# Attention values with V as the stationary operand and the turned weights moving

## The edit

Each block's V high and low parts, side by side, become the stationary operand (128x128), and the turned weights move, 128 columns for each of the high and the low part. A block of keys then takes two products in place of three, and their sum is a head's output turned, with the two halves of V in partitions 0 to 63 and 64 to 127. ScalarE copies it to SBUF (`pv_copy`), and a float32 product with two stacked identities (`halfsum`) adds the halves and turns the head back to token-major (`token_major`). The turned output has columns of its own in bank 7. The modulation products of an iteration now all stand before the value products. The sum, norm and turn of a tile's output are placed later in the next tile, and TensorE waits for them later.

```diff
-        tiny = sb("tiny", [P, 44])
+        tiny = sb("tiny", [P, 44 + DV])
...
+        halfsum = tiny[:, 44:44 + DV]
+
+
+        pv_head, o_cols = PS[:, 7, 0:P], PS[:, 7, 256:512]
+        headT = SW[:, 0:512].rearrange("p (h c) -> p h c", h=HA)
...
-        ADA_COL = 7 * 512 + HA * DV
-
-        ADA_STEPS = ({(0, 0): (0,), (1, 0): (1,), (3, 0): (2,)},
-                     {(0, 0): (0,), (1, 0): (1,), (2, 1): (2,), (3, 0): (3,)})
+        ADA_COL = 7 * 512 + P
+
+        ADA_STEPS = ({0: (0,), 1: (1,), 3: (2,)}, {0: (0,), 1: (1,), 2: (2,), 3: (3,)})
...
-                    pe.wait_ge(s("wt_lo"), NG * n + (p + 1))
-                    if p == 0 and h == 0 and not (isinstance(r, int) and r == 0):
-
-                        pe.wait_ge(s("o_sum"), r)
+                    pe.wait_ge(s("wt"), NG * n + (p + 1))
                     for i in range(m):
-                        for q, (x, v) in enumerate(((0, 0), (0, 1), (1, 0))):
-                            last = mm(PS[:, 7, h * DV:(h + 1) * DV], WTb(h, p)[:, x, i * P:(i + 1) * P],
-                                      Vst[:, k0 + i, h, v, :],
-                                      start=(k0 + i == 0 and q == 0), stop=(p == NG - 1 and i == m - 1 and q == 2))
+                        for x in range(2):
+
+                            last = mm(pv_head, Vst[:, k0 + i, h, :, :].rearrange("p x e -> p (x e)"),
+                                      WTb(h, p)[:, x, i * P:(i + 1) * P],
+                                      start=(k0 + i + x == 0), stop=(p == NG - 1 and i == m - 1 and x == 1))
                     last.then_inc(s("pv"), 1)
 
-                def modulation(r, h, place):
+                def token_major(r):
+
+                    pe.wait_ge(s("pv_out"), 4 * r + HA)
+                    for h in range(HA):
+                        last = mm(o_cols[:, h * DV:(h + 1) * DV], headT[:, h, :], halfsum, start=True, stop=True)
+                    last.then_inc(S["o_ps"], 1)
+
+                def modulation(r, h):
 
                     if run != "l":
                         return
-                    for i in ADA_STEPS[l].get((h, place), ()):
+                    for i in ADA_STEPS[l].get(h, ()):
                         j = i % ADA_SLOTS[l]
                         pe.wait_ge(ring_landed[j], 16 * (l + 1) * r + (LAT // P * 16 * l + 16 * (i // ADA_SLOTS[l] + 1)))
                         for k in range(KD):
...
 
                 def turn_out(r):
 
-                    pe.wait_ge(s("o_norm"), r + 1)
-
-                    pe.wait_ge(s("wt_lo"), NG * (4 * r + 5) if not (isinstance(r, int) and r == nt - 1) else NG * 4 * nt)
+                    pe.wait_ge(S["o_norm"], r + (done + 1))
                     for j in range(2):
-                        last = nc.tensor.transpose(PS[:, 6, j * P:(j + 1) * P],
+                        last = nc.tensor.transpose(o_cols[:, j * P:(j + 1) * P],
                                                    AO[:, 2, :, :].rearrange("p h e -> p (h e)")[:, j * P:(j + 1) * P],
                                                    ident[:, :])
-                    last.then_inc(s("ot_ps"), 1)
+                    last.then_inc(S["ot_ps"], 1)
...
                         if two:
                             for p in range(1, NG):
                                 turn(*back(r, h, 2), p)
-                        modulation(r, h, 0)
                         scores(r, h, 1)
                         if h == 2 and not first:
+                            token_major(r - 1)
+                        if h == 3 and not first:
+
+                            pe.wait_ge(s("pv_out"), 4 * r + 1)
                             turn_out(r - 1)
-
-                            pe.wait_ge(s("ot_done"), r)
                         if h or not first:
                             turn(*back(r, h, 1), 0)
                         if h < HA - 1 or not last:
                             scores(*((r, h + 1) if h < HA - 1 else (r + 1, 0)), 0)
+                        if h > 2 or not first:
+
+                            pe.wait_ge(s("pv_out"), 4 * r + (h - 2))
+                        if h == 2 and not first:
+                            pe.wait_ge(S["o_sum"], r + done)
+                        if h == 3 and not first:
+                            pe.wait_ge(S["ot_done"], r + done)
+                        modulation(r, h)
                         if two:
                             for p in range(NG):
                                 values(*back(r, h, 2), p)
-                        modulation(r, h, 1)
 
                 scores(0, 0, 0)
                 tile(0, first=True)
...
                         turn(nt - 1, h, 0)
                     for p in range(1, NG):
                         turn(nt - 1, h, p)
+                    pe.wait_ge(s("pv_out"), 4 * nt - HA + h)
                     for p in range(NG):
                         values(nt - 1, h, p)
+                token_major(nt - 1)
...
+                def pv_copy(r, h):
+                    act.wait_ge(s("pv"), NG * (4 * r + h + 1))
+                    if not (isinstance(r, int) and r == 0):
+
+                        act.wait_ge(S["o_ps"], r + done)
+                    A(headT[:, h, :], pv_head, ACT.Copy).then_inc(s("pv_out"), 1)
+
                 def out_hi(r):
-                    act.wait_ge(s("ot_ps"), r + 1)
-                    A(hlr(Y, 2, 0, (t_first + r) * P, P), PS[:, 6, 0:256].rearrange("p (j t) -> p j t", j=2),
-                      ACT.Copy, scale=sm(l, "g_sub")).then_inc(s("ot_hi"), 1)
+                    act.wait_ge(S["ot_ps"], r + (done + 1))
+                    A(hlr(Y, 2, 0, (t_first + r) * P, P), o_cols.rearrange("p (j t) -> p j t", j=2),
+                      ACT.Copy, scale=sm(l, "g_sub")).then_inc(S["ot_hi"], 1)
 
                 def tile(r, first=False):
                     for h in range(HA):
+                        if h == 3 or not first:
+                            pv_copy(*back(r, h, 3))
                         if h >= 2 or not first:
                             for p in range(1, NG):
-                                wt_hi(*back(r, h, 2), p)
+                                wt_copy(*back(r, h, 2), p)
                         exps(r, h, 0)
-                        if h == 2 and not first:
+                        if h == 3 and not first:
                             out_hi(r - 1)
                         if h or not first:
-                            wt_hi(*back(r, h, 1), 0)
+                            wt_copy(*back(r, h, 1), 0)
                         exps(r, h, 1)
 
                 tile(0, first=True)
                 with act.Fori(1, nt) as r:
                     tile(r)
+                pv_copy(nt - 1, 1)
                 for p in range(1, NG):
-                    wt_hi(nt - 1, HA - 2, p)
+                    wt_copy(nt - 1, HA - 2, p)
+                pv_copy(nt - 1, 2)
                 for p in range(NG):
-                    wt_hi(nt - 1, HA - 1, p)
+                    wt_copy(nt - 1, HA - 1, p)
+                pv_copy(nt - 1, 3)
                 out_hi(nt - 1)
 
 
...
-                    dve.wait_ge(s("pv"), NG * (4 * r + 4))
-                    TT(AO[:, 0, :, :], PS[:, 7, 0:256].rearrange("p (h e) -> p h e", h=HA),
-                       rinv[:, :].rearrange("p (h e) -> p h e", e=1).to_broadcast([P, HA, DV]), ALU.mult).then_inc(s("o_sum"), 1)
-                    dve.wait_ge(s("o_sum"), r + 1)
+                    dve.wait_ge(S["o_ps"], r + (done + 1))
+                    TT(AO[:, 0, :, :], o_cols.rearrange("p (h e) -> p h e", h=HA),
...
-                        if h == 2 and not first:
+                        if h == 3 and not first:
                             out_norm(r - 1)
                         if h or not first:
                             combine(*back(r, h, 1))
                         if h == 2 and not first:
+                            out_sum(r - 1)
+                        if h == 3 and not first:
                             out_lo(r - 1)
                         maxima(r, h, 1)
                         if h or not first:
                             wt_lo(*back(r, h, 1), 0)
-                        if h == 1 and not first:
-                            out_sum(r - 1)
...
+            TT(halfsum, ident[:, 0:DV], ident[:, DV:P], ALU.add)
```

## The program it belongs to

```python
def _diff_attend(q, k, v, lam):
    s = jnp.einsum('bhcqd,bhckd->bhcqk', q, k, preferred_element_type=jnp.float32) * (A_DQK ** -0.5)
    p = jax.nn.softmax(s, axis=-1)
    w = p[:, :, 0] - lam * p[:, :, 1]
    return jnp.einsum('bhqk,bhkd->bhqd', w.astype(v.dtype), v)

def _diff_head_out(o, g, lam_init):
    b, h, t, dv = o.shape
    o = _rms_norm(o.transpose(0, 2, 1, 3), g, eps=1e-5) * (1.0 - lam_init)
    return o.reshape(b, t, h * dv)
```

## Baseline

| | before |
|---|---|
| median of three runs | 3705.28 us |
| profiled execution, span | 3709.1 us |
| PE busy | 3221.3 us (87%) |
| DVE busy | 1846.1 us (50%) |
| ACT busy | 1045.0 us (28%) |
| L664, the value products, PE | 115.1 us, 1968 products |
| L650, the turning, PE | 146.9 us, 656 products |
| granted TensorE clock, 2700 to 2800 us | 0.68 |

### One profiled run, no edit

The page is one execution under the profiler, slowest core; times in us unless marked ns, Lnnn a source line. Parts: engine busy times, 40 slices in busy tenths (PEclk is TensorE's granted clock), DMA queues, the critical chain, the costliest instruction groups (busy, mean ns, idle before and its releaser), DMA issues.

```text
span 3709.1 us, 45803 instructions
## 1 busy us (share of the span) xinstructions
PE 3221.3 (87%) x17774; PEld 1859.2 (50%) x17774; DVE 1846.1 (50%) x2565; ACT 1045.0 (28%) x1514; POOL 301.9 (8%) x208
## 2 busy tenths in 40 slices
PE   6798778777889999999999489679787899999997
PEld 6344544566454665555545234445666444444443
DVE  1794745788447211222225595746776364122235
ACT  2311213444344111111113311214444353111122
POOL 2400000000121000000002230000000210000001
PEclk8999669566889999999999699778666999999998
DMA  4110010011112321111111100011111222111112
GB/s 182 48 41 17 6 36 35 35 45 45 50 53 89 115 91 63 40 36 44 40 51 63 56 35 35 6 42 46 57 57 40 80 90 103 51 50 47 51 57 102
DMA packets 59451, 206.87 MB, mean 56 GB/s; under 512 B 7360, under 2 KB 8384, under 8 KB 59328
## 3 DMA queue, kind: packets, MB, share of 16 engines
q1 hardware_dynamic: 58176, 199.89, 15.1%
q10 hardware_dynamic: 1152, 5.24, 0.4%
HBM read 200.91 MB, written 4.19 MB: 55 GB/s over the span
## 4 chain that ended last, share of the span: by engine, by line
PE 54%; issue 26%; DVE 13%; ACT 5%; POOL 1%; DMA 0%; SPq 0%; POOLq 0%; DVEq 0%; ACTq 0%
PE PS L555 49%; DVE R L1578 4%; DVE wlo L1317 2%; PE PS L740 1%; ACT X L1031 1%; ACT R L1029 1%; DVE R L1395 1%; PE PS L613 1%; DVE R L1382 1%; ACT whi L984 1%; POOL st L1945 1%; PE PS L796 1%; DVE R L1700 1%; PE PS L586 1%; DVE X L1674 0%
## 5 line engine op out<-in xcount | busy, mean ns | idle before, releaser
L555 PE MATMUL PS<-R,whi 128*128 128x512 f16 (+1 forms) x7808 | 2131.5, 360 | 121.8 <-DVE wlo L1317 50.1
L555 PE MATMUL PS<-R,wlo 128*128 128x512 f16 (+1 forms) x3904 | 1404.7, 360 | 0.0
L555 PEld LDWEIGHTS PS<-R,whi 128*128 128x128 f16 x7808 | 765.8, 99 | 902.8 <-issue 68.7
L1317 DVE SCALAR_TENSOR_TENSOR wlo<-stage,whi 128x1024 f16<-128x1024 f32 (+1 forms) x260 | 332.0, 1277 | 513.5 <-ACT whi L984 495.7
L555 PEld LDWEIGHTS PS<-R,wlo 128*128 128x128 f16 x3904 | 385.2, 99 | 382.2 <-issue 17.8
L984 ACT ACTIVATE whi<-stage 128x1024 f16<-128x1024 f32 (+1 forms) x260 | 268.7, 1034 | 183.5 <-PE PS L555 133.6
L1876 POOL TENSOR_TENSOR X<-X 128x512 f32<-128x512 f32 (+2 forms) x105 | 154.6, 1475 | 1755.7 <-ACT X L1248 1611.2
L1578 DVE SCALAR_TENSOR_TENSOR R<-X,small,R 128x1024 f32<-128x1024 f32 (+1 forms) x180 | 219.1, 1267 | 1.8
L1816 DVE SCALAR_TENSOR_TENSOR X<-X,PS 128x512 f32<-128x512 f32 (+3 forms) x60 | 62.0, 1034 | 305.6 <-PE PS L555 305.5
L650 PE MATMUL PS<-ident,R 128*128 128x128 f32 x656 | 146.9, 374 | 74.1 <-DVE R L1440 46.9
L1811 DVE SCALAR_TENSOR_TENSOR X<-X,PS 128x512 f32<-128x512 f32 (+3 forms) x60 | 62.1, 1035 | 297.5 <-ACT X L1265 297.5
(11 more groups left out here) (183 smaller groups left out, 2517.6 us busy)
## 6 DMA issues: line engine op xcount, KB each, us to landing
stage<-in_w_gu SPq DMA_DIRECT2D x120, 512.0 KB, 3.4
X<-in_w_ada SPq DMA_DIRECT2D x60, 512.0 KB, 3.5
stage<-in_w_down SPq DMA_DIRECT2D x48, 512.0 KB, 3.5
stage<-in_w_in SPq DMA_DIRECT2D x44, 512.0 KB, 3.5
stage<-in_w_out SPq DMA_DIRECT2D x32, 512.0 KB, 3.5
T<-in_w_ada SPq DMA_DIRECT2D x20, 512.0 KB, 3.5
R<-in_w_ada SPq DMA_DIRECT2D x16, 512.0 KB, 10.4
stage<-in_w_down SPq DMA_DIRECT2D x16, 384.0 KB, 2.9
```

The source lines that it names most:

```text
L555: last = mm(slot(j, t0, t1)[:, c0 - t0:c1 - t0], w[:, j, k, :], row, start=(k == 0 and q == 0), stop=(k == K - 1 and q == 2))
L1317: STT(wlo[:, j, 0:K, :], stage[:, j, 0:K, :], WS, whi[:, j, 0:K, :], ALU.mult, ALU.subtract).then_inc(S["w_lo"], 1)
```

## A guess before measuring

The prediction took a per-head loop through all engines, 8.3 us, to bound latent attention; with modulation 9.5 us. Eight tiles per layer give +24 us and the stretches' ends some 3, hence 3731 us, range 3704 to 3765.

## Timing with the edit

Slower: a run takes 4.0% more time than it did.

The kernel after takes 3860.29 us (median of four runs, 3856.88 to 3862.43) against 3708.51 us before: a ratio of 1.0402, with a 95% interval of 1.0386 to 1.0418. The forecast was 3731 us, at most 3765. It stood 26 us above the three runs known then (3705.28 us); the loss is 152 us.

What follows compares the result with a forecast made beforehand.

Steps and rivals of the forecast that it cites:

- the tiles: Latent attention, eight tiles in each layer: +0.9 us per tile in layer 1, +2.1 in layer 0, +24 us in all.
- the ends: Ends of the three attention stretches: copies and small products there add some 3 us.
- What sets the pace: Latent attention: no engine is full; a loop through all engines, once per head, 8.3 us, sets the pace.
- The modulation enters the loop: Latent attention: modulation products, mostly filling slack before, would stand ahead of the next turning, putting 1.84 us into the loop.
- Its price: Modulation products ahead of the values: 1.85 us added to the loop of a head with modulation.
- The values: Value products: 2560 columns in place of 1920, about 2.3 us or 1.3 us; 0.45 us saved per head with modulation.
- the fast case: Value products at the high clock, about 1.3 us by columns, chosen because the modulation before them lets the clock rise.
- The sum: Loop of a head with modulation: 8.3 + 1.85 - 0.45 - 0.2 (faster turning) = 9.5 us.
- The slack that was left behind: Between turning and second scores: modulation products, 1.84 us, mostly fill slack; PE still idles 1.33 us afterwards.
- The way to the other side: Scores and turning: shorter idle keeps the clock high, tiles some 0.6 us shorter, about 3695 us; chance of faster 0.17.
- The alternative named for a low clock: Value products at a low clock: the kernel would be near 3790 us; no chance of its own given.
- The output chain: A tile's output in latent attention: leaves the loop and hides in VectorE's new wait; no size of its own given.

## Looking back

### Why the prediction was wrong

The direction was right, the size was not: +24 us for the tiles and 3 for the ends were forecast, and +152 us came.

The main cause of the slowdown is the new place of the modulation's products, ahead of the value products, where they lengthen the loop of every head that has them, together with TensorE's low clock there. With this move alone made in the kernel before, it took 3872.5 us (ratio 1.0433), and the granted clock from 2700 to 2800 us, in the second layer, was 0.57 against 0.68; with it alone undone in the kernel after, 3676.94 us (0.9903), and the clock was 0.74 against 0.59. The new value products are not the cause.

- *What sets the pace.* The prediction took a loop per head through TensorE, ScalarE and VectorE, of 8.3 us. That held: VectorE's wait for the copies of the turned weights grew from 73.2 to 243.7 us, which covers the loss.
- *The modulation enters the loop.* It was forecast from the order of the calls, and was right.
- *Its price.* This is the step that failed. It was priced at some 1.85 us, its length at the high clock, on the ground that it "gives the clock time to rise". It ran at a granted clock of 0.50 and took 3.28 us up to the start of the values, and the clock stayed there through the values. The forecast kept the clock of the old places for products in new ones.
- *The values.* They were taken as 0.45 us quicker (the fast case, 1.1 us) and were 0.52 us slower, 2.08 against 1.56 us. The length that the prediction gave for the low clock, about 2.3 us, was right: 2.29 us busy. It chose the other case.
- *The sum.* With the measured lengths a loop is 8.3 + 3.28 + 0.52 = 12.1 us; measured 12.4. The forecast was 9.5. Of the error of 2.9 us per head, 1.4 is in the modulation, 1.0 in the values and 0.5 in the turning of groups 1 and 2, which was to be 0.2 quicker and took 1.28 us against 0.96. Four loops of 12.1 us are 48.4 us per tile, and the tiles of layer 1 took 48.3 us each, so the rest of the sum holds. Nor was 9.5 us right at the high clock: with small added products in TensorE's idle times the modulation took 1.84 us ahead of the values, and the loop 8.35 us, as scores and turning were quicker too. One slip is small: the 38.4 us forecast for a tile of layer 1 is more than four times 9.5, which is 38.0.
- *The slack that was left behind.* The prediction noted that the modulation filled slack and did not ask what its leaving does. TensorE then stood idle for 1.72 and 1.32 us in a loop, where it had stood for 1.33 once. The mean granted clock from 2700 to 2800 us fell from 0.68 to 0.59. From first to last tile of layer 0 it fell only from 0.66 to 0.63, and the loss was as large (70.0 us). A mean counts idle time too: in one loop of the second layer, TensorE worked 3.19 of 3.50 us at the high clock before and 1.10 of 3.50 after.
- *The way to the other side.* It was said that shorter idle times might keep the clock high and save time. Such a loop exists, but the change makes idle time longer. When small products with unused results were added in the gaps, the clock went to 0.97, the modulation took 1.84 us again, and the kernel 3719.36 us, 141 us less. The example given, a loop of 7.1 us in layer 0 "without modulation", was misread: its modulation stands in the slack between turning and scores, where it added nothing to be seen (`768.34 1.85 PE L677 MATMUL PS<-csil,T 128*128 128x2 f32 x16`). The alternative named for a low clock, 3790 us, charged the values alone and left the modulation at its fast price.
- *The output chain.* It was to leave the loop, and the kernel with the modulation put back bears it out: it is 1% faster than the kernel before although its ordinary loops grew from 8.3 to about 9.0 us, and the loop that held a tile's output fell from 11.3 to 8.1 us. This share was read from timelines and not run alone.

How much is place and how much clock is known only in part. Undoing the move in the kernel after gives back 183 us; keeping the move and adding small products, which raise the clock, gives back 141 of them, in spite of the added work. The 42 us between are place and the cost of the added products together. With the same added products in both kernels the move costs 17 to 20 us, but the clock is then 0.97 in one and 0.88 in the other. Only in layer 0 are both at one clock, 0.83: there the move costs 15.0 us, against 86.6 without added products. So most of the move's cost arises together with the low clock; an exact share is not shown.

That the products follow the clock agrees with the Trainium skill, "TensorE: Matmul & The Clock Gate", section "Wait — 56ns, not 53.3ns?": it gives 106.7 ns from start to start for 128 columns at the low clock, and 55.6 ns at the high one. Here 20 value products took 2.08 us to the next group in the kernel after, 104 ns each at 0.50, a little under the page's figure, and 1.11 us in the kernel with the small products added, 56 ns each at 1.00. The same page says in Part 1 that "the default state is throttled, and activity releases the throttle"; this agrees: the small products, which add activity and change nothing else in the order of work, raised the granted clock from 0.59 to 0.97.

### What to carry to other kernels

When a block of products moves, price it at the clock of its new neighbourhood, and ask what idle time it leaves where it stood: work in the slack of TensorE may be keeping its clock up. Count moving columns before calling fewer products a gain: 20 of 128 columns took 2.29 us where 30 of 64 took 1.81, both at the low clock, and 1.28 against 1.04 us at the high one. A move that rides along with a change should be tried by itself, since here it hid a gain of 1% behind a loss of 4%. And look at which instructions the high clock falls on, not only at its mean.

### What the runs showed of the hardware

- Idle times of 1.3 to 1.7 us, two in a loop of 12 us, went with a mean granted clock of 0.59 in the stretch from 2700 to 2800 us; with small products before and after the second scores, which left idle times of 0.99 and 0.69 us, it was 0.97. The loop and the clock seem to hold each other down (at the low clock the products take longer, VectorE comes later, and TensorE waits again); this is a reading of the timelines, and no run separates it.
- A high clock can fall on idle time. In one loop of the kernel after, the granted clock was 0.50 while TensorE worked without a break, rose at about 2768.5 us, was 1.00 from 2769 to 2770 us with TensorE idle, and was 0.50 again from 2772 us.
- The modulation's products, 16 in the trace, with two moving columns each and a float32 weight load of 128 columns, take 3.28 us to the next group at 0.50 and 1.71 us at 1.00 (in the kernel with the small products), 205 and 107 ns each. So this work, nearly all weight loading, follows the clock too.
- Products with unused results in TensorE's idle times made the kernel after 141 us faster, and made the kernel with the modulation in its old place 25 us slower.
